# Moving eight of the low-half subtractions between two stages from VectorE to GpSimd

## The diff under test

In each handover the four activation low halves of t = 0 and the four weight low halves of the next stage's first quad are made by GpSimd, in turn (activation group g, weight unit g), in a new function `low_beside`. Its activation signals go to a new semaphore, `norm_lo_pool`; the others still count `norm_lo`, so that TensorE and GpSimd wait on both. VectorE keeps t = 1 and t = 2 and, at the end of `close_stage`, waits until the four weight units are done. Operations, shapes and data are the same.

```diff
--- before.py
+++ after.py
@@ -256,7 +256,8 @@
             "f_done f_added f_squared gate_ready gate_done coefs_ready")
         sum_f_ready, std_f_ready, x_squared, sum_x_ready, std_x_ready, xn_ready = sems(
             "sum_f_ready std_f_ready x_squared sum_x_ready std_x_ready xn_ready")
-        xt_ready, full_act, full_dve, norm_hi, norm_lo = sems("xt_ready full_act full_dve norm_hi norm_lo")
+        xt_ready, full_act, full_dve, norm_hi, norm_lo, norm_lo_pool = sems(
+            "xt_ready full_act full_dve norm_hi norm_lo norm_lo_pool")
         x0_squared, x0_var, x0_std, x0_ready = sems("x0_squared x0_var x0_std x0_ready")
         ada_used, ada_copied, ada_turned, mods_ready = sems("ada_used ada_copied ada_turned mods_ready")
         rows_landed, sinks_landed, consts_ready = sems("rows_landed sinks_landed consts_ready")
@@ -437,11 +438,23 @@
             nc.gpsimd.affine_select(out=ident[:, :], in_=ident[:, :], compare_op=ALU.not_equal, fill=1.0, base=0,
                                     pattern=[[-1, P]], channel_multiplier=1).then_inc(consts_ready, 1)
 
+            def low_beside(p, q):
+
+                for g in range(4):
+                    pool.wait_ge(norm_hi, 12 * (p - 1) + g + 1)
+                    kts = slice(4 * g, 4 * g + 4)
+                    nc.gpsimd.tensor_tensor(h_lo[:, kts, tokens(0)], full[:, kts, tokens(0)], h_hi[:, kts, tokens(0)].bitcast(F32),
+                                            ALU.subtract).then_inc(norm_lo_pool, 1)
+                    pool.wait_ge(hi_ready, 4 * q + g + 1)
+                    nc.gpsimd.tensor_tensor(w_lo[:, g, :, :], raw[:, g, :, :], w_hi[:, g, :, :].bitcast(F32),
+                                            ALU.subtract).then_inc(lo_ready, 1)
+
             for layer in range(DEPTH):
                 if layer == 0:
                     pool.wait_ge(h_ready, 8)
                 else:
-                    pool.wait_ge(norm_lo, 12 * 2 * layer)
+                    pool.wait_ge(norm_lo, 8 * 2 * layer)
+                    pool.wait_ge(norm_lo_pool, 4 * 2 * layer)
                 pool.dma_start(pw_w[:, :, :], w_conv_pw[layer].rearrange("(k p) n -> p k n", p=P)).then_inc(conv_w_landed, 16)
                 pool.dma_start(pool_w[:, :, :], w_pool[layer].rearrange("g c d -> c g d")).then_inc(conv_w_landed, 16)
                 nc.gpsimd.memset(glu[:, :, 0:C_HALF], 0.0).then_inc(pads_ready, 1)
@@ -521,9 +534,13 @@
                     if i < LAST:
                         normalise(i)
 
-                pool.wait_ge(norm_lo, 12 * (2 * layer + 1))
+                low_beside(2 * layer + 1, quad(layer, Q_MLP))
+                pool.wait_ge(norm_lo, 8 * (2 * layer + 1))
                 nc.gpsimd.memset(facc[:, :, :, :], 0.0).then_inc(facc_zero, 1)
                 pool.wait_ge(facc_zero, layer + 1)
+                if layer < DEPTH - 1:
+                    low_beside(2 * layer + 2, quad(layer + 1, 0))
+
 
         @block.scalar
         def _(act):
@@ -925,21 +942,14 @@
                 modulate(p, 0, 3, layer, k, shift)
                 sum_squares_x(r, 2)
                 norm_x(p, 2)
-                for g in range(4):
-                    norm_low(p, 0, g)
-                modulate(p, 1, 1, layer, k, shift)
-                norm_low(p, 1, 0)
-                modulate(p, 1, 3, layer, k, shift)
-                for g in range(1, 4):
-                    norm_low(p, 1, g)
-                modulate(p, 2, 1, layer, k, shift)
-                norm_low(p, 2, 0)
-                w_low(0, q)
-                modulate(p, 2, 3, layer, k, shift)
-                for g in range(1, 4):
-                    norm_low(p, 2, g)
-                    w_low(g, q)
+                for t in (1, 2):
+                    modulate(p, t, 1, layer, k, shift)
+                    norm_low(p, t, 0)
+                    modulate(p, t, 3, layer, k, shift)
+                    for g in range(1, 4):
+                        norm_low(p, t, g)
                 between()
+                dve.wait_ge(lo_ready, 4 * q + 4)
 
             def gain(k, layer, g0):
                 return pa[:, layer, g0:g0 + DT].unsqueeze(2).to_broadcast([P, DT, 2])
@@ -1415,7 +1425,8 @@
 
             def h_wait(p, j):
 
-                pe.wait_ge(norm_lo, 12 * (p - 1) + 8 + j + 1)
+                pe.wait_ge(norm_lo_pool, 4 * (p - 1) + j + 1)
+                pe.wait_ge(norm_lo, 8 * (p - 1) + 4 + j + 1)
 
             def ada_unit(n, j):
```

## The program it belongs to

```python
h = rms_norm(x, lp['g_pre1']) * (1.0 + sc1) + sh1
z = h @ lp['w_in']
...
mix = jnp.concatenate([attn, pool, conv], axis=-1) @ lp['w_out']
x = x + g1 * rms_norm(mix, lp['g_post1'])
h = rms_norm(x, lp['g_pre2']) * (1.0 + sc2) + sh2
f = jnp.square(jax.nn.relu(h @ lp['w_mlp1'])) @ lp['w_mlp2']
x = x + g2 * rms_norm(f, lp['g_post2'])
```

## The kernel as it stood

| quantity | value |
|---|---|
| median of 3 | 3460.14 us |
| lowest, highest | 3459.76, 3468.33 us |
| profiled execution, its own time | 3468.33 us |
| span of the profile | 3466.5 us |
| PE (TensorE matmul) busy | 3265.1 us (94%) |
| DVE (VectorE) busy | 2062.5 us (59%) |
| ACT (ScalarE) busy | 1119.0 us (32%) |
| POOL (GpSimd) busy | 363.8 us (10%) |
| granted TensorE clock | 0.96 of full |

### One profiled run, no edit

How to read it: one execution, slowest core, us unless ns; L and a number is a source line. 1 busy time by engine, 2 the same in 40 slices (tenths; PEclk the granted TensorE clock), 3 DMA queues, 4 the chain that set the end, 5 groups by cost and what they waited for, 6 DMA issues and landing times.

```text
span 3466.5 us, 49576 instructions
## 1 busy us (share of the span) xinstructions
PE 3265.1 (94%) x17787; PEld 2852.7 (82%) x17787; DVE 2062.5 (59%) x2904; ACT 1119.0 (32%) x1567; POOL 363.8 (10%) x331
## 2 busy tenths in 40 slices
PE   5898989979999999999997997997999999999998
PEld 2587756678989989899896996677898898998997
DVE  2358654378787877887778497755433333334334
ACT  2122322253323233233234323435332332332332
POOL 0048022000000000000000193410000000000000
PEclk8799989989999999999998999998999999999999
DMA  9864466646666666666662432232444444444442
GB/s 304 280 200 160 160 225 200 205 127 212 196 223 210 210 201 216 209 217 188 224 194 92 143 109 89 68 97 74 128 127 128 128 125 130 127 125 128 129 127 95
DMA packets 430227, 566.00 MB, mean 163 GB/s; under 512 B 17688, under 2 KB 296848, under 8 KB 429744
## 3 DMA queue, kind: packets, MB, share of 16 engines
q1 hardware_dynamic: 427840, 560.02, 51.4%
q0 software_dynamic: 1344, 4.33, 0.4%
q10 hardware_dynamic: 944, 0.32, 0.0%
HBM read 560.93 MB, written 3.67 MB: 163 GB/s over the span
## 4 chain that ended last, share of the span: by engine, by line
PE 77%; DVE 7%; DMA 6%; issue 6%; ACT 3%; SPq 1%; DVEq 0%; ACTq 0%
PE ps L1343 37%; PE ps L1351 32%; DMA ada_raw<-in_w_ada_dram 4%; DVE ada_sums L1256 2%; PE ps L1426 2%; DMA raw<-in_w_in_dram 2%; PE ps L1456 1%; PE ps L1590 1%; DVE conv L1029 1%; ACT w_hi L533 1%; DVE w_lo L805 1%; PE ps L1564 1%; PE ps L1372 1%; PE ps L1578 1%; ACT facc L574 1%
## 5 line engine op out<-in xcount | busy, mean ns | idle before, releaser
L805 DVE TENSOR_TENSOR w_lo<-raw,w_hi 128x1024 fp32r<-128x1024 f32 x672 | 829.0, 1235 | 943.3 <-ACT w_hi L533 932.1
L533 ACT ACTIVATE w_hi<-raw 128x1024 fp32r<-128x1024 f32 x672 | 710.5, 1058 | 1604.1 <-PE ps L1351 811.2
L1343 PE MATMUL ps<-h_hi,w_hi 128*128 128x384 f32 x2816 | 960.7, 341 | 14.4 <-DVE w_lo L805 14.3
L1343 PE MATMUL ps<-h_lo,w_hi 128*128 128x384 f32 x2816 | 952.9, 338 | 0.0
L1343 PE MATMUL ps<-h_hi,w_lo 128*128 128x384 f32 x2816 | 952.5, 338 | 0.0
L1351 PE MATMUL ps<-w_hi,hid_hi 128*128 128x512 f32 x1536 | 603.7, 393 | 11.1 <-issue 7.7
L1351 PE MATMUL ps<-w_hi,hid_lo 128*128 128x512 f32 x1536 | 600.6, 391 | 0.0
L1351 PE MATMUL ps<-w_lo,hid_hi 128*128 128x512 f32 x1536 | 600.4, 391 | 0.0
L1343 PEld LDWEIGHTS ps<-h_hi,w_hi 128*128 128x128 f32 x2816 | 537.7, 191 | 32.6 <-DVE w_lo L805 17.0
L1343 PEld LDWEIGHTS ps<-h_lo,w_hi 128*128 128x128 f32 x2816 | 537.7, 191 | 0.9
L1343 PEld LDWEIGHTS ps<-h_hi,w_lo 128*128 128x128 f32 x2816 | 537.5, 191 | 0.0
(11 more groups left out here) (189 smaller groups left out, 2321.3 us busy)
## 6 DMA issues: line engine op xcount, KB each, us to landing
raw<-in_w_mlp_dram SPq DMA_DIRECT2D x512, 512.0 KB, 3.9
ada_raw<-in_w_ada_dram SPq DMA_DIRECT2D x384, 512.0 KB, 4.7
raw<-in_w_in_dram SPq DMA_DIRECT2D x96, 512.0 KB, 4.6
raw<-in_w_out_dram SPq DMA_DIRECT2D x64, 512.0 KB, 4.3
out_dram<-x SPq DMA_DIRECT2D x6, 512.0 KB, 2.6
x<-in_x_sample_dram SPq DMA_DIRECT2D x1, 2048.0 KB, 10.4
pw_w<-in_w_conv_pw_dram POOLq DMA_DIRECT2D x2, 1024.0 KB, 7.7
x<-in_x_prompt_dram SPq DMA_DIRECT2D x1, 1024.0 KB, 5.2
```

Source lines behind the costliest of these rows:

```text
L533: nc.scalar.activation(w_hi[:, j % 4, :, :], raw[:, j % 4, :, :], ACT.Copy).then_inc(hi_ready, 1)
L805: nc.vector.tensor_tensor(w_lo[:, j % 4, :, :], raw[:, j % 4, :, :], w_hi[:, j % 4, :, :].bitcast(F32), ALU.subtract).then_inc(lo_ready, 1)
L1343: last = nc.tensor.matmul(ps[:, 2 * pair + t, 0:TOK], w[:, j % 4, k, P * t:P * t + P], v[:, kt + k, :], start=begin and k == 0 and i == 0, ...
```

## Expected

TensorE is busy 94% of the span outside the handover gaps, so only these can give time. Of 1.2 us gained per handover, 0.8 is lost to contention: 0.4 net, 1.2 us in all, giving 3459 us, range 3452 to 3466.

## Timing with the edit

The edit cost 0.57% of the run time.

The changed kernel took 3479.28 us in the median of 6 executions (3470.96 to 3491.01), beside 3459.09 us (3456.22 to 3468.33, also 6) for the kernel before. The ratio is 1.0057, with a 95% interval of 1.0036 to 1.0079: the change made the kernel slower, by about 20 us.

What follows compares the result with a forecast made beforehand.

Steps and rivals of the forecast that it cites:

- What bounds the place, and what is removed: At each handover TensorE waits for VectorE's last activation half, then the first weight subtraction; removing the latter's 1.22 us gains about 1.2.
- taking block 0's activation low halves off VectorE gives nothing: The four token-block-0 subtractions leave VectorE at a place where it would only wait for ScalarE afterwards.
- GpSimd is hidden: GpSimd's eight operations take 12 us, up to 19, starting near 2374 and ending at 2386 to 2393, before the fourth unit's need.
- The price of contention: Five VectorE activation subtractions before the start lose 0 to 0.27 us each beside GpSimd, 0 to 1.4 per handover; 0.8 taken.
- The strongest slower case: Both engines halve their pace; GpSimd needs over 24 us, TensorE stalls some 5 at fourth unit and next quad; slower 0.06.

## Afterwards

### Why the prediction was wrong

The prediction was 3459 us, with a range up to 3466; the changed kernel took 3479.28 us, against 3459.09 before. The main cause of the 20 us is exclusion between the two engines, whole operation by whole operation. Five of VectorE's activation low halves stand on the path to each stage's first matmul, and while GpSimd runs a subtraction of 1.7 to 2.8 us, a VectorE subtraction that came second starts its work only when GpSimd's ends. (A low half is the subtraction that makes the low part of a split operand.) In the third handover four of the five took 9.17 us (1.97 + 7.20) instead of about 2.6 (0.69 + 1.90). All three handovers together grew by 16.85 us; the measured difference of the medians is 20.2 us with an interval of about 12 to 27 us. Each held-up low half of that handover ended 0.55 to 0.56 us after a GpSimd subtraction ended. Three runs bear the exclusion out. Eight unused GpSimd subtractions in each handover, added beside an otherwise unchanged VectorE, cost 21.2 us. The changed kernel took 3466.28 us with each of GpSimd's operations cut into two, and 3458.49 us, as much as the kernel before, with each cut into four.

Point by point:

- *What bounds the place, and what is removed.* The prediction said that TensorE's start waits for VectorE's last activation subtraction and the first weight subtraction, and that the 1.2 us of the latter would go. Right: the chain of waits after the change has no weight subtraction in front of the first matmul. With the contention nearly out of the way, GpSimd's operations in quarters, the handover was 0.74 us shorter than before, of the 1.2 us forecast: VectorE still waited 0.23 us, and 0.25 us instead of 0.04 passed before the first matmul. That taking block 0's activation low halves off VectorE gives nothing was right too: with these alone moved the kernel took 3461.00 us against 3460.01.
- *GpSimd is hidden.* The prediction had it end between 2386 and 2393 us and wanted its last unit near 2400. It ended at 2388.80, and TensorE never waited for it. The sizes were a little off: 1.26 to 1.72 us and 2.34 to 2.81 us an operation instead of 1.0 and 2.0.
- *The price of contention: the step that failed.* It was named as what eats the gain, and sized at 0 to 0.27 us an operation, 0.8 us a handover, from the difference between the shortest (636 ns) and the median (910 ns) two-source operation beside GpSimd in the convolution. The wait measured 6.6 us a handover (1.28 at the first low half, 5.30 at the row of three), eight times as much. The wait is the rest of the other engine's operation, so it had to be taken from the length of that operation, not from a median elsewhere. That median mixed several kinds of meeting in the convolution, mostly with GpSimd's multiplications, with its additions, and with nothing. The additions read two tensors, as the moved subtractions do, and beside them the kernel before already waited in this way; one meeting with an addition (L466) and one with a multiplication (L465), from its trace:

```profile
228.57 1.05 POOL L466 TENSOR_TENSOR conv<-conv,conv_p 128x414 f32<-128x414 f32 x1
228.76 1.30 DVE L1029 SCALAR_TENSOR_TENSOR conv<-glu,pc,conv  x1
229.60 1.66 POOL L465 TENSOR_SCALAR conv_p<-glu,pc 128x414 f32<-128x414 f32 x1
229.99 0.99 DVE L1029 SCALAR_TENSOR_TENSOR conv_odd<-glu,pc,conv_odd 128x414 f32<-128x414 f32 x1
```

All 48 of VectorE's L1029 operations that began during such an addition took 1.30 to 1.36 us instead of 0.64 and ended 0.44 to 0.46 us after it (here 230.06 after 229.62). The 81 that began during a multiplication took 0.64 to 1.00 us and did not wait for its end. The additions took 0.97 us in the median, the moved subtractions 1.3 to 2.8 us.

- *The strongest slower case.* It gave about 3475 us, near the result, with another mechanism: GpSimd so slow that the fourth unit starves TensorE. That did not happen; the loss is all in front of the first matmul. And its chance was put at 0.06 together with all else that is slower, for want of sizing the lock.

The Trainium skill has this mechanism in "SBUF — State Buffer", section "Who interferes with whom": a VectorE instruction with two SBUF inputs contends with a GpSimd instruction that reads SBUF, and whoever issues first keeps the shared pair for the whole instruction. By that rule a low half that comes second waits for the end of the GpSimd operation in flight, and the trace agrees: the ends lie 0.55 to 0.56 us apart in the changed kernel, 0.54 and 0.56 us with GpSimd's operations cut in two. Beside the convolution's multiplications, which read SBUF as well, the measurement differs: 81 VectorE operations took at most 1.00 us and did not wait for the end. No run shows why. The same section says that a VectorE instruction with at most one SBUF input, outside its two-port modes, does not contend; the modulations, which read PSUM, kept 1.35 us beside a busy GpSimd.

What stays open is who gets the next turn in a row of operations. With whole and half operations the two engines alternated after GpSimd had come first; where VectorE came first, with quarters and once in each handover beside a whole unused operation, it ran three in a row. So the quarters owe their result in part to who came first (VectorE, by 0.03 us in the third handover), and this was not varied by itself.

### What to carry to other kernels

Before work moves from VectorE to GpSimd, look at what VectorE will run beside it: a VectorE operation with two tensors in SBUF can wait for a whole GpSimd operation, so the price is counted in GpSimd operations met, times their length, on the critical path. Moved work was harmless where the two did not meet on that path (with the activation low halves alone the kernel took 1 us more of 3460, within the noise). Cutting GpSimd's operations into four brought 3479 back to 3458 us, no faster than before the move, and with an order of arrival that a margin of 0.03 us decided. A busy time that stays the same although work has left the engine was the sign of the waiting.

### What was not expected of the hardware

- The wait follows the length of GpSimd's operation: stretches of 13.06, 9.64 and 6.70 us with whole, half and quarter operations of the same total work, against 7.44 us with none; with quarters VectorE also came first at the row of three.
- GpSimd suffers as well: in the changed kernel its 128x512 subtraction ranged from 1.26 to 1.73 us and its 128x1024 one from 2.34 to 2.81 us; among the unused subtractions the 128x1024 one took 4.03 us instead of 2.62 when VectorE came first with three in a row.
- A VectorE operation with one SBUF source was held up too: two scalings of 128x1024 took 2.43 us instead of 1.42 us where GpSimd's first subtraction ran, in the changed kernel and with the activation low halves alone. In the third handover of the changed kernel GpSimd's operation ended at 2374.09 us and the second scaling at 2374.65, 0.56 us later.
